# First stage of a decoder layer reordered: the log and scan work of a token group behind three other projections, the output projection a group later

**Profile.** How to read it: one execution, slowest core, us unless ns; L and a number is a source line. 1 busy time by engine, 2 the same in 40 slices (tenths; PEclk the granted TensorE clock), 3 DMA queues, 4 the chain that set the end, 5 groups by cost and what they waited for, 6 DMA issues and landing times.

```text
span 979.0 us, 16577 instructions; the slowest of 8 cores (969.2 to 979.0 us)
## 1 busy us (share of the span) xinstructions
PE 907.8 (93%) x5547; PEld 466.6 (48%) x5547; DVE 450.4 (46%) x665; ACT 379.1 (39%) x630; POOL 182.1 (19%) x302
## 2 busy tenths in 40 slices
PE   4967798899889989998999999999999999999994
PEld 2434344544445444443475464645554444444442
DVE  3084547747572777579621122212113344444444
ACT  2365575486456554412321121111113333333333
POOL 6402301230140023232120000000001122122111
PEclk9987899899899999999899999999999999999999
DMA  9995107413525768854129953050520222222111
GB/s 183 159 198 140 44 7 216 152 55 94 150 87 87 202 194 227 174 145 119 44 40 164 168 85 51 1 86 1 86 93 6 89 92 67 71 92 85 57 56 54
DMA packets 71898, 100.88 MB, mean 103 GB/s; under 512 B 4155, under 2 KB 55035, under 8 KB 71801
## 3 DMA queue, kind: packets, MB, share of 16 engines
q1 hardware_dynamic: 42377, 70.43, 24.0%
q0 software_dynamic: 29440, 29.40, 20.7%
HBM read 101.87 MB, written 28.18 MB: 133 GB/s over the span
## 4 chain that ended last, share of the span: by engine, by line
PE 73%; DVE 9%; issue 5%; DMA 5%; ACT 5%; POOL 1%; SPq 0%; DVEq 0%; ACTq 0%; POOLq 0%
PE pg L808 31%; PE pg L1027 17%; PE pg L667 7%; PE pg L1052 6%; PE pg L665 2%; DMA hst<-xp 2%; PE pg L783 2%; DVE L L1500 2%; DMA uds<-u 2%; PE pg L699 1%; PE pg L1060 1%; ACT junk L1079 1%; ACT xtok L1079 1%; DMA u<-uds 1%; DVE x2st L1453 1%
## 5 line engine op out<-in xcount | busy, mean ns | idle before, releaser
L808 PE MATMUL pg<-xn2T,slot 128*128 128x512 bf16 (+1 forms) x1600 | 291.6, 344 | 0.0
L808 PEld LDWEIGHTS pg<-xn2T,slot 128*128 128x128 bf16 x1600 | 156.2, 98 | 131.2 <-issue 7.4
L1027 PE MATMUL pg<-wdn,hid 128*128 128x512 bf16 (+1 forms) x748 | 166.6, 379 | 0.0
L1695 DVE TENSOR_TENSOR hid<-hid,pg 128x512 bf16<-128x512 bf16 (+1 forms) x110 | 65.2, 593 | 203.9 <-PE pg L808 199.5
L1079 ACT ACTIVATE hid<-pg 128x512 bf16<-128x512 f32 (+1 forms) x110 | 57.3, 522 | 236.3 <-PE pg L808 236.3
L1027 PEld LDWEIGHTS pg<-wdn,hid 128*128 128x128 bf16 (+1 forms) x748 | 73.0, 99 | 84.3 <-issue 0.4
L1052 PE MATMUL pg<-wpgs,xn3T 128*128 128x512 bf16 (+1 forms) x272 | 64.3, 379 | 3.0 <-DVE xn3T L1838 3.0
L667 PE MATMUL pg<-xnT_odd,win 128*128 128x512 bf16 x256 | 59.3, 392 | 4.9 <-DVE lnB L1565 3.3
L1831 DVE TENSOR_TENSOR hd<-hd,pg 128x512 f32<-128x512 f32 (+1 forms) x34 | 23.4, 687 | 83.0 <-PE pg L1027 83.0
L474 POOL TENSOR_SCALAR ss<-ss 128x1 f32<-128x1 f32 (+1 forms) x68 | 14.1, 207 | 251.2 <-ACT junk L1079 197.0
L667 PE MATMUL pg<-xnT_even,win 128*128 128x512 bf16 x256 | 57.9, 387 | 1.5 <-DVE xnT_even L1453 1.5
(11 more groups left out here) (228 smaller groups left out, 1140.9 us busy)
## 6 DMA issues: line engine op xcount, KB each, us to landing
u<-uds SPq DMA_DIRECT2D x64, 135.0 KB, 4.8
hst<-xp SPq DMA_DIRECT2D x16, 512.0 KB, 6.3
h1s<-hst SPq DMA_DIRECT2D x16, 512.0 KB, 4.9
hd<-h1s SPq DMA_DIRECT2D x16, 512.0 KB, 4.1
yp<-yb SPq DMA_DIRECT2D x16, 512.0 KB, 2.9
xst<-xp SPq DMA_DIRECT2D x13, 512.0 KB, 4.8
win<-w_in POOLq DMA_DIRECT2D x5, 1024.0 KB, 24.2
slot<-wg POOLq DMA_DIRECT2D x5, 1024.0 KB, 11.6
```

Of the source, the lines that this page charges most:

```text
L808: ins = e.matmul(bk[:, :cn], lhsT=w[:, k, 128 * n:128 * n + 128], rhs=xn2T[min(col, 3)][:, k, c0 - 512 * min(col, 3):c0 - 512 * min(col, 3 ...
L1027: ins = e.matmul(bk[:r, :], lhsT=hid[:, k, tok(i)], rhs=wd[:, k, 512 * half:512 * half + 512], start=(k == 0), stop=(k == 21))
L1695: e.tensor_tensor(out=h_, in0=h_, in1=B.at(("ff", k_, 1))[:, :cn], op=ALU.mult).then_inc(*N("hid", k_))
```

**Starting point.**

- time, median of 3 runs: 979.37 us
- profiled execution, its own time: 980.6 us
- its span, slowest core: 979.0 us
- TensorE matmul busy: 907.8 us (93%)
- VectorE busy: 450.4 us (46%)
- ScalarE busy: 379.1 us (39%)
- GpSimd busy: 182.1 us (19%)
- spans of the eight cores: 969.2 to 979.0 us
- granted TensorE clock of the cores: 0.973 to 0.983
- group 0, its scans to its last head output: 48.7 to 105.0 us
- group 1, group 2, group 3: to 190.4, to 278.8, to 365.5 us

**Task.**

```python
xn = rmsnorm(h, norm_mix)
proj = xn @ w_in                       # columns q, fg, iv, og, ca, cg, 512 each
forget = lb + (1.0 - lb) * sigmoid(fg)
o, s_new = hgrn2_scan(silu(q), 1.0 - forget, iv, log(forget), s0)   # 4 heads, 128x128 state
o_a = rmsnorm(o, hgrn_out_norm) * silu(og)
u = ca * sigmoid(cg)
z = depthwise_conv_31(concat(buf0, u)) + conv_dw_bias
z = (z - mean(z)) * rsqrt(var(z) + EPS) * conv_ln_gain + conv_ln_bias
o_b = silu(z)
h = h + concat(o_a, o_b) @ w_out
xn2 = rmsnorm(h, norm_ffn)
h = h + (silu(xn2 @ w_ffn_gate) * (xn2 @ w_ffn_up)) @ w_ffn_down
gate = sigmoid(rmsnorm(h, norm_ple) @ w_ple_gate)
y = rmsnorm(h + gate * (p_l @ w_ple_proj), norm_final)
```

**Modification.** On TensorE the order of the projections becomes f, q, v, og, cg, ca, with k turned and the scores made between the second and the third chunk of ca; f and q of the next group follow the head outputs, mixed with the convolution; the output projection of group g-1 stands behind the state updates of group g, and the sums for the layer norm behind two chunks of q of the next group. The other engines' lists are reordered to match: ScalarE takes the logs after q and the exponentials with them, VectorE scans between the copies of v, and the layer norm of group g-1 is finished in group g. The layer norm is written as z less the mean (VectorE, four times) and then times the inverse deviation (two on VectorE, two on GpSimd) where before each engine made two products and two differences. The shifted copies of u have two buffers where they had four, so block c waits for the convolution of block c-2. Tiles of x are loaded ahead into the room of cat, and the last normalized tiles go straight to their place in SBUF.

```diff
-IN_ORDER = ("f", "q", "og", "cg", "ca", "v")
+IN_ORDER = ("f", "q", "v", "og", "cg", "ca")
...
-    u4 = at("u4", HID + 8192, [128, 4, 4, 540], BF16)
+    u4 = at("u4", HID + 8192, [128, 2, 4, 540], BF16)
...
-            if g:
-                e.wait_ge(*W("cv_ps", g - 1, c))
-                if c >= 2:
-                    e.wait_ge(*W("out_ps", 4 * g - 1, 1))
+            if c >= 2:
+                e.wait_ge(*W("cv_ps", g, c - 2))
+            elif g:
+                e.wait_ge(*W("cv_ps", g - 1, c + 2))
...
-
+
+        def turns_and_scores(g):
             k_turn(g, 0)
             k_turn(g, 1)
             for h in H4:
                 scores(g, h)
-            if g == 0:
-                conv(g, 0)
-            conv(g, 1)
...
+        turns_and_scores(0)
+        in_chunk(0, "ca", 0)
+        in_chunk(0, "ca", 1)
+        for c in range(4):
+            updates(0, c)
+        in_chunk(0, "ca", 2)
+        in_chunk(0, "ca", 3)
+        for i in range(4, 8):
...
+            out_tile(0, c)
+        in_chunk(1, "f", 0)
+        in_chunk(1, "f", 1)
+        out_gone(0, 0, 1)
+        conv(0, 0)
+        in_chunk(1, "f", 2)
...
+        for g in range(1, NG):
+
+            i0 = 4 * g - 4
+            in_chunk(g, "v", 0)
+            in_chunk(g, "v", 1)
+            if g < 3:
+                transposes(4 * g + 4, "xT", "xnT")
+                transposes(4 * g + 5, "xT", "xnT")
+            in_chunk(g, "v", 2)
+            norm_sums_gone(g - 1)
+            in_chunk(g, "v", 3)
+            if g == 3:
+                in_sample("v")
+            in_block(g, "og")
+            in_block(g, "cg")
+            if g < 3:
+                transposes(4 * g + 6, "xT", "xnT")
+                transposes(4 * g + 7, "xT", "xnT")
+            if g == 2:
+                transposes(16, "xT", "xnT")
+            in_chunk(g, "ca", 0)
+            in_chunk(g, "ca", 1)
+            turns_and_scores(g)
+            in_chunk(g, "ca", 2)
+            in_chunk(g, "ca", 3)
+            if g == 3:
+                in_sample("ca")
             for c in range(4):
                 updates(g, c)
-            if g == 0:
-                transposes(4, "xT", "xnT")
-                transposes(5, "xT", "xnT")
-            else:
-                transposes(4 * g - 2, "x2T", "x2st")
-                transposes(4 * g - 1, "x2T", "x2st")
+            out_proj(i0)
+            out_proj(i0 + 1)
+            out_proj(i0 + 2)
+            for c in range(4):
+                out_tile(g, c)
+            conv(g, 0)
+            transposes(i0, "x2T", "x2st" if g < 3 else "xn2T")
+            out_proj(i0 + 3)
+            transposes(i0 + 1, "x2T", "x2st" if g < 3 else "xn2T")
+            conv(g, 1)
+            out_gone(g, 0, 1)
+            if g == 3:
+                break
+            in_chunk(g + 1, "f", 0)
+            out_gone(g, 2)
+            in_chunk(g + 1, "f", 1)
+            out_gone(g, 3)
+            transposes(i0 + 2, "x2T", "x2st")
             conv(g, 2)
+            in_chunk(g + 1, "f", 2)
+            in_chunk(g + 1, "f", 3)
+            transposes(i0 + 3, "x2T", "x2st")
             conv(g, 3)
             for c in range(4):
-                B.drop(("U", g, c))
-            for c in range(4):
-                if g == 0 and c >= 2:
-                    transposes(4 + c, "xT", "xnT")
-                out_tile(g, c)
-                ln_stat(g, c)
-            if g == 0:
-                B.drop(("ln1", g))
-                B.drop(("ln2", g))
-            if g == 3:
-                break
-
-            in_block(g + 1, "f")
-            in_block(g + 1, "q")
...
+            in_chunk(g + 1, "q", 0)
+            in_chunk(g + 1, "q", 1)
+            norm_sums(g)
+            in_chunk(g + 1, "q", 2)
+            in_chunk(g + 1, "q", 3)
             if g == 2:
                 in_sample("f")
...
-            in_block(g + 1, "ca")
-            for s in range(4):
-                out_proj(4 * g + s)
-            conv(g + 1, 0)
-            transposes(4 * g, "x2T", "x2st")
-            in_chunk(g + 1, "v", 0)
-            in_chunk(g + 1, "v", 1)
-            transposes(4 * g + 1, "x2T", "x2st")
-            in_chunk(g + 1, "v", 2)
-            in_chunk(g + 1, "v", 3)
-            if g == 2:
-                in_sample("v")
-        half(0, 0)
-        half(1, 0)
-        half(0, 1)
-        half(1, 1)
+        unit(0)
+        out_gone(3, 2, 3)
+        transposes(10, "x2T", "xn2T")
+        conv(3, 2)
+        unit(1)
+        transposes(11, "x2T", "xn2T")
+        conv(3, 3)
...
+        def z_less_mean(g):
+            for c in range(4):
                 e.wait_ge(*W("zb", g, c))
                 e.wait_ge(*W("sqz", g, c))
-                e.tensor_tensor(out=z[:, c, :], in0=z[:, c, :], in1=lnA[:], op=ALU.mult).then_inc(*N("z_rs_v", g, c))
-            for c in (0, 1):
-                e.wait_ge(*W("mr", g))
-                e.wait_ge(*W("z_rs_v", g, c))
-                e.tensor_tensor(out=z[:, c, :], in0=z[:, c, :], in1=lnB[:], op=ALU.subtract).then_inc(*N("z_ln", g, c))
+                e.scalar_tensor_tensor(out=z[:, c, :], in0=ln_sum(g, 1), scalar=-1.0 / 512, in1=z[:, c, :], op0=ALU.mult, op1=ALU.add).then_inc(*N("z_sub", g, c))
+
+        def z_scaled(g, c):
+            e.wait_ge(*W("rs_ln", g))
+            e.wait_ge(*W("z_sub", g, c))
+            e.tensor_tensor(out=z[:, c, :], in0=z[:, c, :], in1=lnA[:], op=ALU.mult).then_inc(*N("z_rs_v", g, c))
...
+        e.wait_ge(*W("consts_mask"))
+        for g in range(NG):
+            i0 = 4 * g - 4
+
+            if g:
+                variance(g - 1)
+                z_less_mean(g - 1)
+            log_sums(g, 0)
+            v_out(g, 0)
+            log_sums(g, 1)
+            v_out(g, 1)
+            qk_head(g, 0)
+            log_sums(g, 2)
+            v_out(g, 2)
+            qk_head(g, 1)
+            log_sums(g, 3)
+            if g:
+                z_scaled(g - 1, 0)
+            v_out(g, 3)
             if g == 3:
-                e.wait_ge(*W("inS_ps", "v"))
-                e.tensor_copy(out=VS[:TS, :], in_=B.at(("v", "S"))[:TS, :]).then_inc(*N("vS"))
+                samples_sums()
+            qk_head(g, 2)
+            if g:
+                z_scaled(g - 1, 1)
+            qk_head(g, 3)
+            gains(g)
...
+            conv_in(g, 0)
+            conv_in(g, 1)
+            scores_out(g, 0)
+            scores_out(g, 1)
+            conv_in(g, 2)
+            scores_out(g, 2)
+            conv_in(g, 3)
+            scores_out(g, 3)
+            if g == 3:
+                samples_conv_in()
+            state_step(g, 0)
+            state_step(g, 1)
+            residual(i0)
+            state_step(g, 2)
+            state_step(g, 3)
+            residual(i0 + 1)
+            residual(i0 + 2)
+            head_sums(g, 0)
+            head_sums(g, 1)
+            head_out(g, 0)
+            head_sums(g, 2)
+            x2_turned(i0)
+            head_out(g, 1)
+            head_sums(g, 3)
+            residual(i0 + 3)
+            head_out(g, 2)
+            x2_turned(i0 + 1)
+            head_out(g, 3)
```

More of the change, by code:

```diff
@@ new lines, in pool @@
+        rstd(0, 4, W("ss0", 4))
+        rstd(0, 5, W("ss0", 5))
+        rstd(0, 6, W("ss0", 6))
+        rstd(0, 7, W("ss0", 7))
+        for g in range(NG):
+            i0 = 4 * g - 4
+            if g:
+                e.wait_ge(*W("edge", g - 1, 3))
+                e.tensor_copy(out=elm[:, g, :, 0:1], in_=elm[:, g - 1, :, 4:5]).then_inc(*N("elm0", g))
+                rstd(1, i0, W("ss1", i0))
+                rstd(1, i0 + 1, W("ss1", i0 + 1))
+                rstd_o(4 * g)
+                rstd_o(4 * g + 1)
+                rstd(1, i0 + 2, W("ss1", i0 + 2))
+                zb(g, 0)
+                rstd_o(4 * g + 2)
+                rstd_o(4 * g + 3)
+                zb(g, 1)
+                rstd(1, i0 + 3, W("ss1", i0 + 3))
+            else:
+                for c in range(4):
+                    rstd_o(c)
+                zb(g, 0)
+                zb(g, 1)
+            zb(g, 2)
+            zb(g, 3)
+            if g == 0:
+                for j in range(2):
+                    e.dma_start(out=wout[:, j, :, :], in_=ksrc(w_out, 512 * j, 512)).then_inc(*Dm("w_out%d" % j))
+            if g < 3:
+                u_tail(g)
+            if g < 2:
+                rstd(0, 4 * g + 8, W("ss0", 4 * g + 8))
+                rstd(0, 4 * g + 9, W("ss0", 4 * g + 9))
+            if g == 2:
@@ L558, in pool @@
-            zb(g, 0)
-            zb(g, 1)
-            if g == 0:
[L561 to L570, removed]
+            z_scaled(g, 2)
+            z_scaled(g, 3)
@@ L910, in pe @@
             transposes(s, "xT", "xnT")
-        for name in IN_ORDER:
+        for name in ("f", "q", "v", "og", "cg"):
             in_block(0, name)
         e.wait_ge(*W("consts_all"))
-        for g in range(NG):
+        def turns_and_scores(g):
             k_turn(g, 0)
@@ new lines, in pe @@
+        in_chunk(0, "ca", 2)
+        in_chunk(0, "ca", 3)
```

(199 more changed lines are left out.)

468 lines of the change are left out of this document (167 added, 301 removed).

**Predicted.** TensorE was taken to set the pace from 48.7 to 365.5 us, with 54 us above its own work. About 12 us back in group 0, 14 in later groups, two lost: 24 off 979.4, or 955 us, range 940 to 970.

**Outcome.** The edit cost 2.9% of the run time.

The changed kernel takes 1007.03 us (median of 4 runs, 1006.28 to 1007.31) against 979.65 us for the kernel before on the same chip. The ratio is 1.0287, 95% interval 1.0273 to 1.03: slower by 27 us where 24 us less had been forecast. The matmuls are as many as before and their busy time is nearly the same, 911.4 us against 907.8; the span of the profiled execution grew from 979.0 to 1005.4 us.

What follows compares the result with a forecast made beforehand.

Steps and rivals of the forecast that it cites:

- the turn of k: TensorE's wait to turn k behind the scans, which VectorE ends: 8.1 and 3.8 us.
- the convolution behind the return of u: TensorE's named wait at the convolution until u returns: 5.0 us.
- The two buffers for u: Each second reload of u waits for a convolution and shows its DMA trip on TensorE; part of the 985 us case.
- Group 0: First group's stretch from 48.7 us: about 12 of its 24 us come back, idle time and clock together.
- The three later groups: Groups after the first: about 14 of their 30 us come back, idle time and clock together.
- can keep up on average: In the later groups VectorE is busy 49 to 56 us of 85 to 88, so it keeps up on average.
- three projections: The change puts three projections between the logs and turning k, so VectorE and ScalarE work while TensorE has ready matmuls.
- The end of the stage: Last convolution and output projection now fall between feed-forward units: two microseconds lost.
- The way to end slower that the forecast named: VectorE's strict order holds banks and k: two new waits of about 3 us per group, 985 us; slower 0.08.
- the forecast's gain at the clock: From 48.7 to 365.5 us, TensorE's clock is lowered after gaps; full clock would have saved 16.5 us.

**Why the prediction was wrong.**

**The forecast and the outcome.** Forecast was 955 us (940 to 970); the kernel takes 1007.0 us, 2.87% more than before. The main cause of the slowdown is in the lists of the engines that feed TensorE: the reordering put work that TensorE needs at once behind work that waits for a DMA or another engine. With two such places mended, the time goes from 1.0287 to 1.0076 of the kernel before, 20.6 of the 28 us. The cause of the other 7.4 us is open.

**The waits that the change was to remove.** The forecast named the turn of k, "behind the scans", 8.1 and 3.8 us, and the convolution behind the return of u, 5.0 us. None of these waits is left, but the first was misread. Only the 3.8 us, in group 0, were a wait for k itself. In groups 1 to 3 of the kernel before k was ready 9 to 12 us before TensorE came to turn it, and the 8.1 us were a wait for a transpose bank: VectorE had not yet copied a normalized tile out of it, since it had stood 5.1 to 5.9 us for a load of hst, the rows to which the output projection is added, and 1.5 to 1.7 us for a small copy on GpSimd that was queued behind the norms of the output tiles. So what the scans lead to was covered in these groups already. The wait that was there came from the order of the helpers' lists, as the two do that now cost most.

The two buffers for u, feared as the strongest way to end slower, cost TensorE no direct wait. In SyncE's list they cost 5.9 us of waiting for convolutions in group 1, ahead of the store described below; what that is worth was not run.

**Group 0, forecast to give back 12 of 24 us.** Right in direction, too large: up to the end of f and q of group 1 the gain is 4.1 us, with TensorE idle 13.6 instead of 17.8 us from 48.7 us on. New waits stand there, 3.0, 1.7 and 3.4 us for VectorE to take the x tiles; no run mended them.

**The three later groups, forecast to give back 14 of 30 us, since VectorE is busy 49 to 56 us of 85 to 88 and so can keep up on average.** This is the step that failed. These groups lost 29.9 us, 14.8 and 14.5 of them in groups 1 and 2. There was no wait for k itself to win back there, as said above, and new waits came. VectorE did stay under 60% busy; its average was never what counted. Each engine works its list in order, and what decides is what the next item waits for:

- VectorE copies the turned normalized tiles into one buffer in SBUF, x2st, from which they go to DRAM. This buffer was stored by a DMA that SyncE had queued behind such a load of hst, itself waiting 5.1 us for another store to land. VectorE stood 11.7 us for the buffer with the copies of the turned heads behind it. With this store ahead of that load and of the store it waits for, and nothing else changed, the kernel took 1.0177 of the kernel before: 10.7 us less than with the change as it was.
- The sample tile was placed ahead of ca in group 2. Its load could start only when tile 14 had been read, and a small copy on GpSimd that VectorE needs was queued behind its norm. TensorE waited 10.0 us for that chain. With the sample tile moved behind the scores and the copy ahead, the kernel took 1.0197: 8.8 us less. The copy alone gave about 2.4 of them, at the edge of the noise.
- The logs, scans and exponentials form a block of 20.2 us in which ScalarE frees no bank. The change left 13.8 us of chunks that TensorE can reach in it, and in group 1 TensorE waited 5.9 us for banks. Before the change the block began at 138.0 us and the turn of k came at 168 us; in between stood ca, four tiles of output projection, one block of the convolution and v, and TensorE waited 0.26 us. So the turn of k had more in front of it before the change than three projections. The three projections that the change puts there do not cover the block, since the kernel has six PSUM banks for them and v, og and cg need VectorE and ScalarE to empty them. With both other faults mended and the scans left out, the time fell another 10.4 us; the kernel before was not run so, and how much of this the change brought is open.

**The end of the stage, forecast to lose two microseconds where the last convolution and output projection fall between feed-forward units.** Up to the start of that output projection group 3 lost 0.6 us (counted in the 29.9 already), and from there to the end 0.6 us more: at most 1.2 us, about as said.

**The way to end slower that the forecast named: VectorE's strict order holds banks at new places, two waits of 3 us per group, 985 us.** The right kind of cause, given too small a size and, with a chance of 0.08 for slower, too little weight. In groups 1 and 2 the waits of VectorE on a DMA or on GpSimd were 5 to 12 us each, and TensorE's idle time grew by 11.1 and 12.6 us, not by 6.

**The clock.** Also the forecast's gain at the clock turned round: where 16.5 us stood to be gained, groups 1 and 2 lost another 5.6 us. The Trainium skill, in "TensorE: Matmul & The Clock Gate", Part 1, says that "the default state is throttled, and activity releases the throttle". By that rule more waiting costs twice, and the trace agrees: the granted clock fell from 0.96 and 0.94 to 0.93 and 0.90 in the two groups in which idle time grew.

**What to carry to other kernels.**

For a wait that a change is to remove, look for the item that ended it and not only for the engine: of 11.9 us before the turn of k, 8.1 were a bank and not the scans. Before reordering lists around a busy engine, write down for each helper engine what its next item waits for, DMA queues included: an average load of 60% hid stops of 5 to 12 us. A store that frees a single buffer goes ahead of anything in its queue that waits for a landing, and a tiny item that another engine needs goes ahead of items that wait. To hide a chain of 20 us, count only the work that the hiding engine can do before its PSUM banks are full, for those banks are emptied by the very engines that are in the chain.

**What the runs showed of the hardware.**

After a long wait TensorE's clock is lower, after several short ones of nearly the same sum it was not. In group 1, waits of 0.46, 2.12, 2.72 and 0.60 us left the 16 matmuls behind them at 3.61 us; with VectorE's copies of v moved ahead of the scans there was one wait of 6.72 us in the same place, 0.8 us more in all, followed by 16 matmuls in 6.54 us, which is 409 ns for each against 226 ns, close to the lower level of 1.2 GHz against 2.4 GHz. The Trainium skill, in "TensorE: Matmul & The Clock Gate", section "Wait — 56ns, not 53.3ns?", gives 426.7 and 215.7 ns from start to start for 512 columns at the two levels, and these durations agree with it within 5%.

This did not make the single wait dearer in the end. The 2.9 us that the slow matmuls cost came back within the group: the next 16 matmuls took 3.62 us instead of 5.34 and the waits for x tiles were shorter, and the group took 97.0 us against 99.0. It was shorter on every core, 96.1 to 97.0 us against 96.7 to 99.3. That kernel was slower as a whole, by about 11 us, but it lost them in the next two groups: 108.2 us against 102.8 in group 2, where the moved copies lengthened the block of logs and scans from 20.2 to 23.7 us, and 98.8 against 95.1 in group 3. What gathering the waits alone is worth was not run.
